# A reordered end of the third mixer: taps, late tiles and a channel norm on three engines

### What does this kernel compute?

```python
CC_TAPS, CC_WIDTH, SB_HEADS, HEAD_DIM_2 = 31, 512, 8, 64

def stick_breaking(q, k, v):
    # A[t,s] = sigmoid(z_ts) * prod_{s<j<t} (1 - sigmoid(z_tj)), s < t; o_t = sum_s A v_s
    def one_block(args):
        qi, start = args
        z = jnp.einsum("bqhd,bkhd->bhqk", qi, k) / math.sqrt(dh)
        before = (kpos[None, :] < (start + jnp.arange(BLOCK_Q))[:, None])[None, None]
        log_beta = jax.nn.log_sigmoid(z)
        log_rest = jnp.where(before, log_beta - z, 0.0)
        later = lax.cumsum(log_rest, axis=3, reverse=True) - log_rest
        a = jnp.where(before, jnp.exp(log_beta + later), 0.0)
        return jnp.einsum("bhqk,bkhd->bqhd", a, v)
    ...

def odd_mixer(h, w_in, w_out, w_cc, b_cc, ln_g, ln_b):
    a, gate, q, k, v = jnp.split(h @ w_in, ...)
    g = a * jax.nn.sigmoid(gate)
    g = causal_dwconv(g, w_cc) + b_cc            # 31 taps, causal
    y_c = jax.nn.silu(layer_norm(g, ln_g, ln_b)) # over the 512 channels
    y_d = stick_breaking(heads(q), heads(k), heads(v))
    return jnp.concatenate([y_c, y_d], axis=-1) @ w_out
```

### Which lines change?

TensorE takes 8 of the 31 taps of the last convolution block, VectorE 23. On VectorE the low part of unit 27, the last scans and weights of the attention and the lower part of tile 7 move behind the mean. On ScalarE the four squares go to four buffers in place of two, the last turned attention block is copied behind the first SiLU, in a bank of its own, and the upper part of tile 7 comes last. On TensorE the product `pv(3, 2)` stands ahead of the mean, two thirds of `fill(0)` ahead of the variance, and `turned(3, 3)`, `fill(3)` and `pv(3, 3)` behind it. The late tiles are taken in the order 0, 1, 2, 3, 7, and tiles 0 and 1 are multiplied for all four units before any unit goes on.

```diff
-PE_TAPS = 6
-VE_TAPS = CC_TAPS - PE_TAPS
+PE_TAPS = (6, 6, 6, 8)
+VE_TAPS = tuple(CC_TAPS - n for n in PE_TAPS)
...
+    def turned_bank(p, i, hh):
+        return bank[6 if hh == 0 else 4 if (p, i) == (3, 3) else 3]
+
+    def squared(n):
+        return (ln_sq, gs)[n // 2][:, n % 2]
...
     def act(act, after):
...
         take_awT(3, 2)
-        take_awT(3, 3)
         for n in range(4):
             act.wait_ge(M.ln_c, n + 1)
-            wait(act, M.ln_var, n - 1)
-            act.activation(ln_sq[:, n % 2], cv[:, n], ACT.Square).then_inc(M.ln_sq, 1)
-        y_high(3)
+            act.activation(squared(n), cv[:, n], ACT.Square).then_inc(M.ln_sq, 1)
...
         silu(0)
+        yc_high(0)
+        take_awT(3, 3)
         silu(1)
-        yc_high(0)
+        yc_high(1)
         silu(2)
-        yc_high(1)
+        yc_high(2)
         silu(3)
-        yc_high(2)
         yc_high(3)
+        y_high(3)
...
     def dve(dve, after):
...
-        taps(3, 19, VE_TAPS)
+        taps(3, 19, VE_TAPS[3])
         both(3)
-        lo(27)
         with_pe_taps(3)
         ln_adds(3)
-        weights(3, 3)
+        scan(3, 6)
         dve.wait_ge(M.ln_mean, 1)
         for n in range(4):
             dve.tensor_tensor(cv[:, n], cv[:, n], bank[4][:], ALU.subtract).then_inc(M.ln_c, 1)
-        y_lower(3)
+        scan(3, 7)
+        aw(3, 6)
+        aw(3, 7)
+        lo(27)
         dve.wait_ge(M.ln_rs, 2)
...
+        y_lower(3)
...
     def pe(pe, c, after):
...
         fill(1)
+        pv(3, 2)
         pe.wait_ge(M.ln_add, 3)
         pe.wait_ge(M.sig, 62)
         pe.matmul(bank[4][:], k.ones_half[:], ln_sum[:], start=True, stop=True).then_inc(M.ln_mean, 1)
-        pv(3, 2)
-        turned(3, 3)
         pe.wait_ge(M.ev_c, 4)
-        fill(0)
+        fill(0, early[:2])
         for n in range(4):
             pe.wait_ge(M.ln_sq, n + 1)
-            pe.matmul(bank[5][:], k.ones_half[:], ln_sq[:, n % 2], start=n == 0, stop=n == 3).then_inc(M.ln_var, 1)
+            pe.matmul(bank[5][:], k.ones_half[:], squared(n), start=n == 0, stop=n == 3).then_inc(M.ln_var, 1)
+        fill(0, early[2:])
+        turned(3, 3)
+        fill(3)
         pv(3, 3)
-        fill(3)
...
-    return Names(sp=sp, act=act, dve=dve, pe=pe, pool=pool, y_ready=y_ready, late=(7, 0, 1, 2, 3))
+    return Names(sp=sp, act=act, dve=dve, pe=pe, pool=pool, y_ready=y_ready, late=(0, 1, 2, 3, 7), outer=2)
...
     def proj_pe(pe, c, st, ab, ready, late, outer, nxt):
...
                     if first and late is not None:
-                        for k in late:
+                        if j == 0:
+                            for k in late[:outer]:
+                                ready(k)
+                                for n in range(4):
+                                    products(pe, st, 0, n, bank[n][:], (H, L), ab, (k,), False, False)
+                        for k in late[outer:]:
                             if j == 0:
                                 ready(k)
                             last = products(pe, st, 0, j, bank[m][:], (H, L), ab, (k,), False, k == late[-1])
```

### What did one profiled run look like?

How to read it: one execution, slowest core, us unless ns; L and a number is a source line. 1 busy time by engine, 2 the same in 40 slices (tenths; PEclk the granted TensorE clock), 3 DMA queues, 4 the chain that set the end, 5 groups by cost and what they waited for, 6 DMA issues and landing times.

```text
span 2405.4 us, 31188 instructions
## 1 busy us (share of the span) xinstructions
PE 2360.6 (98%) x11050; PEld 1904.2 (79%) x11050; DVE 1296.7 (54%) x1840; ACT 994.4 (41%) x1481; POOL 158.8 (7%) x140
## 2 busy tenths in 40 slices
PE   9999999999999899999999999999999999999998
PEld 8888887777777688888877778888877767888887
DVE  5444346566656644443464575554258986655424
ACT  4222225766667532232244444333234454433322
POOL 0000001334333100000000000000000000000000
PEclk9999999999999999999999999999999999999999
DMA  4332322222222233232232222223213222233321
GB/s 166 98 97 98 112 92 93 85 90 84 83 91 83 70 97 96 96 116 96 68 102 85 88 76 96 99 96 114 96 35 107 77 64 71 87 96 99 116 96 48
DMA packets 62185, 219.94 MB, mean 91 GB/s; under 512 B 7664, under 2 KB 12272, under 8 KB 62112
## 3 DMA queue, kind: packets, MB, share of 16 engines
q1 hardware_dynamic: 60944, 216.86, 27.6%
q10 hardware_dynamic: 1168, 2.12, 0.3%
HBM read 216.83 MB, written 2.12 MB: 91 GB/s over the span
## 4 chain that ended last, share of the span: by engine, by line
PE 83%; DVE 8%; ACT 5%; issue 3%; DMA 0%; ACTq 0%; DVEq 0%; SPq 0%
PE bank L1872 26%; PE bank L1874 25%; PE bank L1873 25%; DVE wL L1865 1%; ACT m_prob L239 1%; PE bank L549 1%; ACT wH L1860 1%; DVE m_prob L358 1%; DVE m_acc L1379 1%; PE bank L592 0%; PE bank L981 0%; DVE m_mx L363 0%; PE bank L1009 0%; PE bank L2250 0%; PE bank L2249 0%
## 5 line engine op out<-in xcount | busy, mean ns | idle before, releaser
L1872 PE MATMUL bank<-H,wH 128*128 128x512 f32 x3012 | 1189.9, 395 | 15.8 <-DVE wL L1865 6.1
L1874 PE MATMUL bank<-H,wL 128*128 128x512 f32 x3012 | 1174.1, 390 | 0.0
L1873 PE MATMUL bank<-L,wH 128*128 128x512 f32 x3012 | 1173.8, 390 | 0.0
L1865 DVE TENSOR_TENSOR wL<-raw,wH 128x1024 fp32r<-128x1024 f32 (+1 forms) x361 | 470.7, 1311 | 619.2 <-ACT wH L1860 619.1
L1872 PEld LDWEIGHTS bank<-H,wH 128*128 128x128 f32 x3012 | 566.3, 188 | 147.1 <-issue 15.8
L1874 PEld LDWEIGHTS bank<-H,wL 128*128 128x128 f32 x3012 | 566.1, 188 | 119.6
L1873 PEld LDWEIGHTS bank<-L,wH 128*128 128x128 f32 x3012 | 566.4, 188 | 117.6 <-issue 3.6
L1860 ACT ACTIVATE wH<-raw 128x1024 fp32r<-128x1024 f32 (+1 forms) x361 | 396.6, 1107 | 214.3 <-PE bank L1874 206.1
L2069 ACT ACTIVATE H<-prod 128x512 f32 (+1 forms) x88 | 55.7, 632 | 243.9 <-DVE prod L2134 243.9
L2114 DVE TENSOR_TENSOR gate_s<-bank,rstd 128x512 f32<-128x512 f32 x88 | 60.8, 691 | 107.5 <-PE bank L1874 107.3
L2134 DVE TENSOR_TENSOR prod<-silu_g,bank 128x512 f32<-128x512 f32 x88 | 60.3, 685 | 80.2 <-PE bank L1874 74.1
(11 more groups left out here) (269 smaller groups left out, 1689.3 us busy)
## 6 DMA issues: line engine op xcount, KB each, us to landing
raw<-in_w_ffn_gu SPq DMA_DIRECT2D x88, 512.0 KB, 3.4
raw<-in_w_in SPq DMA_DIRECT2D x56, 512.0 KB, 3.6
raw<-in_w_ffn_down SPq DMA_DIRECT2D x32, 704.0 KB, 4.1
raw<-in_w_up_2a SPq DMA_DIRECT2D x44, 512.0 KB, 3.4
raw<-in_w_up_2b SPq DMA_DIRECT2D x44, 512.0 KB, 3.4
raw<-in_w_in_even SPq DMA_DIRECT2D x24, 512.0 KB, 4.3
raw<-in_w_in_odd SPq DMA_DIRECT2D x24, 512.0 KB, 3.4
raw<-in_w_down_2a SPq DMA_DIRECT2D x16, 704.0 KB, 4.1
```

Source lines behind the costliest of these rows:

```text
L1865: dve.tensor_tensor(w_l, raw_at(st, j), w_h.bitcast(F32), ALU.subtract).then_inc(S.lo_done, 1)
L1872: pe.matmul(out, w_h, xh[:, k0 + k], start=start and k == ks[0], stop=False)
L1873: pe.matmul(out, w_h, xl[:, k0 + k], start=False, stop=False)
L1874: last = pe.matmul(out, w_l, xh[:, k0 + k], start=False, stop=stop and k == ks[-1])
```

### What were the times without the change?

| what | value |
|---|---|
| median of 3 runs | 2408.24 us (2406.68 to 2408.42) |
| the profiled execution's own time | 2407.15 us |
| its span | 2405.4 us, granted clock 0.996 of full |
| PE busy | 2360.6 us (98%) |
| DVE busy | 1296.7 us (54%) |
| ACT busy | 994.4 us (41%) |
| chain that ended last | PE 83%, DVE 8%, ACT 5%, issue 3% |

### What was expected?

The prediction took a chain through three engines, not TensorE's work, as the bound. Of 13.4 us not needed, 4.6 us would remain: 8.8 us gained, less a few tenths for semaphores, giving 2399.8 us, between 2397.3 and 2403.5.

### Did it help?

The kernel needs nearly the same time, 0.37% less.

The changed kernel takes 2398.93 us (median of 8 runs, 2396.9 to 2402.36) against 2408.17 us before in the same comparison (8 runs, 2405.58 to 2410.04). The ratio is 0.9963, with a 95% interval of 0.9954 to 0.9972: 9.2 us less. The forecast was 2399.8 us, between 2397.3 and 2403.5.

A forecast was written before the change was run, and what follows sets the result against it.

The forecast's parts named there:

- a sum of 8.8 us: Whole stretch: 13.4 us that no multiplication needs, against 4.6 us left, a gain of 8.8 us less some tenths for semaphores.
- a chain through three engines: Where the change acts, the kernel was said to be bound by this chain and not by TensorE's work.
- The low clock: After TensorE's waits of 4.87 and 2.89 us: lower granted clock, counted as 3.4 + 1.7 = 5.1 us lost.
- The mean: VectorE ahead of the channel norm's mean: two taps and a 1.22 us split leave its way, 2.6 us.
- The leftovers: Time still lost after the change, by estimate: tap matmuls, two waits for copied weights and lower clock, 4.6 us.
- Six more tap matmuls: TensorE, from the two taps taken over from VectorE: 1.4 us of remaining cost.
- The wait for the copied weights of block 2: TensorE waits 0.9 us for these, since their scores come later by the six added tap matmuls.
- The one ahead of the last product with v: TensorE waits 1.8 us, as ScalarE copies that product's weights only behind the first SiLU.
- The lower clock: Granted clock still below full after the change: 0.5 us of remaining cost.
- Four units in turn: Tiles 0 and 1 for all four units give TensorE 24 matmuls, 5.5 us, while tiles 2, 3 and 7 are made.
- Nothing taken back: Behind the mixer TensorE is the limit, so nothing there was to take back the gain.
- the strongest counter-case: Clock stays at 1.2 GHz through the 60 late matmuls: 13.8 us added, 2413 us; no separate chance given.

### Why was the prediction right, and which of its terms were not?

**The main cause.** The third mixer ends in a chain over three engines: mean, centred blocks, squares, variance, logarithm, SiLU, first finished tile. Work that the next link did not need stood on all three engines between its links and, on VectorE, ahead of the mean; the change moves it away. Most of what that saves lies in one stretch, from the mean's matmul to the logarithm, which took 13.14 us before and 6.31 us after: 6.83 of the 9.17 us by which the trace's stage is shorter (the medians are 2408.17 and 2398.93 us). With only this chain reordered, and VectorE's work ahead of the mean and the unit-by-unit order left as before, the stretch takes 7.42 us; with everything changed except this order it takes 11.82 us. So 5.5 us of the stretch are the order (11.82 to 6.31 at full clock) and 1.3 us the low clock (13.14 to 11.83 when TensorE is only kept at work in its waits).

What the order removed can be read link by link, in two kernels at full clock: the one with everything changed except this order, and the changed one. From the mean to the first centred block it took 3.29 us and now takes 1.16, as VectorE's second scan and its weights no longer stand between. From there to the first square it took 2.25 and takes 0.72 us, as ScalarE no longer copies the last turned block first. From the square to the variance's first matmul it took 0.90 and takes 0.69 us. From there to the logarithm it took 5.38 and takes 3.74 us: the squares have four buffers in place of two, and ScalarE no longer takes the upper part of tile 7 ahead of the logarithm, which waited for the last product with v. The nine matmuls of the output product that TensorE did between mean and variance were hardly on this path.

**No single part carries the gain.** The new order costs something elsewhere: against the kernel with everything but the order, the mean comes 0.48 us later, the way from the logarithm to tile 0 is 0.80 us longer, and the rest of the stage 1.44 us. Taken out of the changed kernel the order is worth 5.51 - 2.72 = 2.79 us of the stage. VectorE's work ahead of the mean is worth 2.88 us in the same way, and the units in turn 1.46 us. By these traces the remaining 2.0 us of the 9.17 are saved by either the order or the other parts, whichever comes first.

**The direction and the size of the whole: right.** The forecast was 2399.8 us with a sum of 8.8 us; measured were 2398.93 us and 9.2 us. The view that a chain through three engines was the bound, and not TensorE's work, held: the same busy time, 2359.4 us against 2360.6, fits into a span 8.8 us shorter. The sum counted idle time and low clock of TensorE; it had no term for the order of the chain.

**The low clock: the term was mis-sized, 5.1 us where the runs show 2.5 at most.** The prediction multiplied the missing share of the granted clock by the length of each window, 0.80 and 0.52 after the wait of 4.87 us, 0.84 and 0.82 after the one of 2.89 us. Part of the first window was the wait itself, where a low clock costs nothing, and behind it slow matmuls covered waits for VectorE. With filler matmuls in both waits, and no wait shortened, the clock stayed at 1.00 and the stage got 2.46 us shorter; the transposes then waited 1.51 us for VectorE's weights. So some of that term was waits of the chain under slow matmuls: 1.2 us of it is seen there, and where the remaining 1.5 us lay was not worked out. The loss is not a fixed one either: an execution with the same program up to the logarithm lost 1.20 us less to the low clock. As the change removed hidden waits too, a term 2.6 us too large stood in for waits that the sum did not list, and that the total came out near is in part luck.

**The mean: 2.6 us were to leave VectorE's way to it, and it came 1.78 us earlier.** Two taps and a split did leave that way: against a mark that both kernels share, the scaled k of the last pair, the sum of the four blocks was ready 2.27 us earlier (at 1966.78 us of the trace). But the product with v that the change puts ahead of the mean waited 1.82 us for weights that ScalarE copies behind a table load, and the mean's matmul follows it at 1967.32. Without that product ahead of it the mean starts 32.50 us behind the common mark, with it 32.98. With the taps and the split put back the stage is 2.88 us longer than after, 1.79 of it to the mean and 1.06 us a clock that falls behind a wait of 3.12 us; the medians, 2403.69 and 2398.93 us, lie 4.8 us apart, and no trace shows where the rest of that is.

**The leftovers, 4.6 us in the estimate, some 3.8 in the trace.** Six more tap matmuls were to cost 1.4 us; against the common mark the last matmul ahead of the mean's wait starts only 0.46 us later, as a wait of 0.75 us for VectorE on the way is gone. The wait for the copied weights of block 2 was put at 0.9 us and is 1.82, against 0.89 us with only the chain reordered. The two terms together are 2.28 us, where 2.3 were forecast. The one ahead of the last product with v was put at 1.8 us and is 1.48. The lower clock was put at 0.5 us and did not occur in the traced execution. What the prediction did not list: the way from the logarithm to TensorE's first matmul with tile 0 grew from 5.30 to 6.10 us. Tile 0 itself is ready sooner, 4.77 us behind the logarithm, but the last product with v, whose weights are copied behind the first SiLU, stands ahead of it on TensorE.

**Four units in turn: right in kind.** They fill the time while tiles are made, but their worth depends on the rest. Taken out of the changed kernel they cost 1.46 us (2400.89 us). Added alone to the kernel before, in the order 7, 0, 1, they shorten the way from tile 0 to the end of the stage by 2.80 us (2404.9 us). There tile 7 is early and its twelve matmuls stand in the wait for tile 0, and the clock does not fall behind it; in the changed kernel tile 7 comes last and cannot fill that wait. By the traces the reordered chain and the other parts give 4.78 and 6.38 us alone and 9.17 together; of this overlap of 2.0 us, 1.3 lie behind tile 0, and the later mean is 0.5 us more. That the changed kernel would gain by an early tile 7 was not tried.

**Nothing taken back, and the strongest counter-case did not come.** All of the 9.17 us stand at the end of the stage, and the span is 8.8 us shorter. The counter-case was a clock at 1.2 GHz through the 60 late matmuls; it stayed at full in all windows of the stage, in the one execution that was traced. Its price of 13.8 us took 0.23 us more for each matmul; by the starts of matmuls at the two levels, 0.43 and 0.23 us apart, it would have been 12 us.

The Trainium skill, page "TensorE: Matmul & The Clock Gate", section "Part 1: The HAM clock gate", has the two levels, 1.2 and 2.4 GHz, and start-to-start times of 426.7 and 215.7 ns at 512 columns. The traces agree on the first (0.43 us, from 1990.31 to 1990.74 in the kernel before) and show 0.23 us for the second, by which this document goes.

### What carries over to other kernels?

Where a chain over several engines ends a stage, look at what stands on each engine between two of its links, and move behind the chain whatever the next link does not need; here that was worth 5.5 us between mean and logarithm, more than any single wait of TensorE in this stage. Then look at what the new order costs elsewhere: here 2.7 of the 5.5 us came back ahead of the mean and behind the logarithm. A low granted clock is not a loss of its full share: take away the idle time in the window, and ask which wait the slow matmuls cover, best by a run that keeps TensorE busy and changes nothing else. Gains of parts that fill the same waits need not add (by the traces 4.8 and 6.4 us alone, 9.2 together; the medians cannot tell), so a part can have one price when added alone and another when taken away last. And a part of one or two microseconds is not read from one trace: the same program lost 1.2 us less in one execution than in another.

### What did the runs show of the hardware that was not expected?

- In this stage the granted clock fell behind TensorE's waits of 4.87 and 2.89 us in the kernel before, of 3.12 us with VectorE's work put back ahead of the mean, and of 3.11 us with the reordered chain alone. It stayed at 1.00 with a wait of 2.15 us in the kernel with everything changed except the order of the chain, and of 1.82 and 1.48 us in the changed one. The length of a wait alone did not decide it: in an earlier stage, which the change does not touch, TensorE waited 2.14 us in the kernel before and the clock stayed at full, and in the changed kernel it waited 1.94 us and the clock fell to 0.71 in the next five microseconds. The window of the kernel before, then of the changed one:

```profile
430.00:435.00 5.00, 5.00 (x27) 3.82 (x26) 4.90 (x7) 1.51 (x3) 0.00 (x0) 1.00 0.00 0
...
430.00:435.00 5.00, 5.00 (x20) 3.60 (x21) 4.90 (x7) 1.03 (x3) 0.00 (x0) 0.71 0.05 10
```

- With forty matmul passes of 128 columns, a constant as both operands, in 4.63 us of the long wait, the granted clock was 1.00 through it and behind it. The mean's two passes then took 1.13 us instead of 2.08.
- ScalarE's table load between the exponential and the first SiLU took 1.28 us, and the SiLU began 1.31 us behind the exponential's end (1974.35 + 0.63 to 1976.29 us). The Trainium skill, page "ScalarE: Activation LUTs", section "What ACT_TABLE_LOAD costs", gives 1283 ns for the load, which agrees, and about 2.66 us for the whole switch with its drain; in this place the trace shows 1.31 us.
